# A gated 31-tap convolution: the gate's projection block ahead of the value's, its first tap on ScalarE, and the last two chunks' taps in the projection's banks

**Profiler page.** The page is one execution under the profiler, slowest core; times in us unless marked ns, Lnnn a source line. Parts: engine busy times, 40 slices in busy tenths (PEclk is TensorE's granted clock), DMA queues, the critical chain, the costliest instruction groups (busy, mean ns, idle before and its releaser), DMA issues.

```text
span 1828.3 us, 23079 instructions
## 1 busy us (share of the span) xinstructions
PE 1781.8 (97%) x9356; PEld 1416.5 (77%) x9356; DVE 1164.2 (64%) x1684; ACT 722.9 (40%) x1028; POOL 0.2 (0%) x4
## 2 busy tenths in 40 slices
PE   8999989999999999999999999999997999999999
PEld 6867768788888888766788888888763788888887
DVE  5866743777777444667767777533898767777521
ACT  4246514644434333345544444322222644444311
POOL 0000000000000000000000000000000000000000
PEclk9999979999999999999999999999999999999999
DMA  6221101323222223211232322233563222232222
GB/s 228 93 69 61 56 21 32 118 95 102 95 94 97 95 95 104 83 43 35 88 108 93 103 93 92 94 99 107 159 166 108 70 95 101 92 104 90 95 96 78
DMA packets 56090, 171.27 MB, mean 94 GB/s; under 512 B 7848, under 2 KB 8360, under 8 KB 55856
## 3 DMA queue, kind: packets, MB, share of 16 engines
q1 hardware_dynamic: 55984, 169.80, 29.0%
HBM read 159.02 MB, written 2.10 MB: 88 GB/s over the span
## 4 chain that ended last, share of the span: by engine, by line
PE 86%; DVE 9%; ACT 3%; issue 2%; DMA 0%; SPq 0%; DVEq 0%; ACTq 0%
PE bank L179 85%; DVE conf_y L1162 3%; DVE wl L1154 1%; ACT mixer_arena L727 1%; DVE mixer_arena L1154 1%; DVE mixer_arena L1162 1%; ACT wh L727 1%; PE bank L612 1%; DMA raw<-in_w_in 0%; DVE conf_pad L1154 0%; DVE conf_u L1154 0%; DVE conf_y L1159 0%; DVE conf_val L1154 0%; ACT L727 0%; DVE conf_gate L1154 0%
## 5 line engine op out<-in xcount | busy, mean ns | idle before, releaser
L179 PE MATMUL bank<-nh,wh 128*128 128x512 f32 x1520 | 604.3, 398 | 11.5 <-DVE nl L1162 8.3
L727 ACT ACTIVATE wh<-raw 128x1024 fp32r<-128x1024 f32 (+2 forms) x310 | 309.0, 998 | 743.1 <-PE bank L179 733.6
L179 PE MATMUL bank<-nh,wl 128*128 128x512 f32 x1520 | 595.2, 392 | 0.0
L179 PE MATMUL bank<-nl,wh 128*128 128x512 f32 x1520 | 595.0, 391 | 0.0
L1154 DVE TENSOR_TENSOR wl<-raw,wh 128x1024 fp32r<-128x1024 f32 (+2 forms) x310 | 355.5, 1147 | 252.0 <-ACT wh L727 251.0
L179 PEld LDWEIGHTS bank<-nh,wh 128*128 128x128 f32 x1520 | 287.3, 189 | 80.1 <-issue 10.7
L179 PEld LDWEIGHTS bank<-nl,wh 128*128 128x128 f32 x1520 | 287.5, 189 | 61.3 <-issue 2.9
L179 PEld LDWEIGHTS bank<-nh,wl 128*128 128x128 f32 x1520 | 287.4, 189 | 60.8
L179 PE MATMUL bank<-ff_yh,wh 128*128 128x512 f32 x528 | 205.4, 389 | 0.0
L179 PE MATMUL bank<-ff_yh,wl 128*128 128x512 f32 x528 | 205.4, 389 | 0.0
L179 PE MATMUL bank<-ff_yl,wh 128*128 128x512 f32 x528 | 205.4, 389 | 0.0
(11 more groups left out here) (181 smaller groups left out, 1431.8 us busy)
## 6 DMA issues: line engine op xcount, KB each, us to landing
raw<-in_ff_a_up SPq DMA_DIRECT2D x44, 512.0 KB, 3.4
raw<-in_ff_b_up SPq DMA_DIRECT2D x44, 512.0 KB, 3.5
raw<-in_ff_c_up SPq DMA_DIRECT2D x44, 512.0 KB, 3.5
raw<-in_w_in SPq DMA_DIRECT2D x32, 512.0 KB, 3.5
raw<-in_pw SPq DMA_DIRECT2D x24, 512.0 KB, 3.6
conf_shifted<-conf_pad SPq DMA_DIRECT2D x128, 66.0 KB, 2.7
raw<-in_even_in SPq DMA_DIRECT2D x16, 512.0 KB, 3.5
raw<-in_ff_a_down_a SPq DMA_DIRECT2D x8, 512.0 KB, 3.5
```

The source lines that it names most:

```text
L179: return e.matmul(out, lhsT, rhs, start=start, stop=stop, skip_group_check=True)
L727: return e.activation(out, in_, func, **kw).then_inc(n.give(sem), 1)
```

**Starting point.**

| what | value |
|---|---|
| median of 3 runs | 1828.79 us (1828.6 to 1828.89) |
| the profiled execution's own time | 1830.11 us |
| its span | 1828.3 us |
| TensorE busy, share of the span | 1781.8 us, 97% |
| VectorE busy | 1164.2 us, 64% |
| ScalarE busy | 722.9 us, 40% |
| granted TensorE clock, mean | 0.987 of full speed |
| VectorE busy in 1306 to 1386 us | 76.4 of 80 us |
| TensorE busy in the same stretch | 80 of 80 us |
| ScalarE busy in the same stretch | 16.8 of 80 us |
| TensorE busy, clock in 1386 to 1402 us | 8.17 of 16 us, 0.82 |
| shifted copies, from issue to landing, median of 128 | 2.7 us |

**Computes.**

```python
def conformer_conv(h, w_pw1, dw_w, dw_b, ln_g, ln_b, w_pw2):
    a, g = jnp.split(h @ w_pw1, 2, axis=-1)
    u = a * jax.nn.sigmoid(g)
    u = causal_dwconv(u, dw_w, dw_b)          # 31 taps, each channel by itself
    u = jax.nn.silu(layer_norm(u, ln_g, ln_b))
    return u @ w_pw2
```

**Change tried.** Three things change. The gate's block of the projection is computed ahead of the value's (the weights are laid out in that order); the gate is multiplied with `r` on VectorE after the sigmoid, and the value is no longer scaled into a buffer of its own: one multiplication reads its bank and writes `pad`. The first of VectorE's 11 taps, with the bias, becomes an ACTIVATE on ScalarE. The taps of chunks 6 and 7 go to banks 0 and 1 in place of 4 and 5. VectorE finishes a chunk four steps after its projection, ahead of its own taps, in place of three steps after it and behind them. The queue issues the shifted copies one weight load earlier in program order.

```diff
@@ -111,6 +111,8 @@
 
 GROUPS = 33 + 2 * DK + (2 * FC + DK) + 17 + 2 * DK + (2 * FC + DK) + 3 * DK + (2 * FC + DK)
 
+CONV_AT = GROUPS - (2 * FC + DK) - 3 * DK
+
 ROOT_COUNT = {0: 1, 1: 2, 3: 5, 4: 6, 5: 7}
 SMALL = 2 * P
 COMMON = 3 * DK * S + RAWS * BLK + 2 * RING * BLK + NCOLS + SMALL + 4 * S + DK + TB + 1
@@ -167,6 +169,11 @@
 
 def heads_view(t):
     return t.rearrange("p (h n) -> p h n", h=HEADS)
+
+
+def tap_bank(ch):
+
+    return 4 + ch % 2 if ch < DK - 2 else ch - (DK - 2)
 
 
 def tensor_program(c, m1, ff, m2, cf, e):
@@ -658,13 +665,15 @@
 
 
     def taps(ch):
-        q, i = ch % 2, ch % KEPT
+        i, out = ch % KEPT, tap_bank(ch)
         e.wait_ge(c.packed[i], 16 * (ch // KEPT + 1))
         e.wait_ge(c.shifted[i], 16 * SHIFT_LOADS * (ch // KEPT + 1))
         if 2 <= ch < 4:
             e.wait_ge(c.taps_used, ch - 1)
-        elif ch >= 4:
+        elif 4 <= ch < DK - 2:
             e.wait_ge(c.u_chunks, ch - 1)
+        elif ch >= DK - 2:
+            vacate(out)
         for m in range(PACKED):
             if ch == DK - 1 and m == PACKED - 1:
                 e.wait_ge(c.ln_sums, 1)
@@ -673,7 +682,7 @@
                 mm(bank[7][:, :], c.ones[:, :], cf.sum2, True, False)
             for j in range(4):
                 at_w = (4 * m + j) * 32
-                done = mm(bank[4 + q][32 * j:32 * j + 32, :], cf.packed[:, i, at_w:at_w + 32], cf.shifted[:, i, j, 4 * m:4 * m + S],
+                done = mm(bank[out][32 * j:32 * j + 32, :], cf.packed[:, i, at_w:at_w + 32], cf.shifted[:, i, j, 4 * m:4 * m + S],
                           m == 0, m == PACKED - 1)
         done.then_inc(n.give(c.taps_done), 1)
 
@@ -1106,10 +1115,15 @@
         feed()
         if ch == 0:
             root(4)
+        q = ch % 2
+        group()
+        act(cf.gate[:, q, :], cf.gate[:, q, :], ACT.Sigmoid, c.sigmoid_done)
         feed()
-        group(2)
-        q = ch % 2
-        act(cf.gate[:, q, :], cf.gate[:, q, :], ACT.Sigmoid, c.sigmoid_done)
+        group()
+        if ch >= KEPT:
+            e.wait_ge(c.taps_used if ch - KEPT < 2 else c.u_chunks, ch - KEPT + 1)
+        act(cf.y[:, ch % KEPT, :], cf.pad[:, q, TAPS_DW - 1:], ACT.Identity, c.first_tap,
+            scale=col(c, "dw", ch * TAPS_DW + TAPS_DW - 1), bias=col(c, "dw_b", ch))
         if ch == LAG + 1:
             e.wait_ge(c.pivot_done, 1)
             act(cf.pivot, bank[6][:, :], ACT.Copy, c.pivot_ready, scale=1.0 / P)
@@ -1740,17 +1754,15 @@
     def last_taps(ch):
 
         x, y = cf.pad[:, ch % 2, :], cf.y[:, ch % KEPT, :]
-        for tap in range(TAPS_DW - 1, 4 * PACKED - 1, -1):
-            w = col(c, "dw", ch * TAPS_DW + tap)
-            settle()
-            if tap == TAPS_DW - 1:
-                ts(y, x[:, tap:tap + S], w, ALU.mult, c.vec_step, col(c, "dw_b", ch), ALU.add)
-            else:
-                stt(y, x[:, tap:tap + S], w, y, ALU.mult, ALU.add, c.vec_step)
+        e.wait_ge(c.first_tap, ch + 1)
+        for tap in range(TAPS_DW - 2, 4 * PACKED - 1, -1):
+            if tap < TAPS_DW - 2:
+                settle()
+            stt(y, x[:, tap:tap + S], col(c, "dw", ch * TAPS_DW + tap), y, ALU.mult, ALU.add, c.vec_step)
 
     def finish(ch):
 
-        q, y = ch % 2, cf.y[:, ch % KEPT, :]
+        y = cf.y[:, ch % KEPT, :]
         if ch >= 2:
             settle()
             tt(y, y, cf.pivot, ALU.subtract, c.vec_step)
@@ -1767,7 +1779,7 @@
             settle()
             tt(cf.u[:, 1, :], y, cf.pivot, ALU.subtract, c.u_chunks)
         else:
-            tt(cf.u[:, ch, :], bank[4 + q][:, :], y, ALU.add, c.u_chunks)
+            tt(cf.u[:, ch, :], bank[tap_bank(ch)][:, :], y, ALU.add, c.u_chunks)
         if ch == DK - 1:
             return
         settle()
@@ -1786,25 +1798,24 @@
         arrive()
         if ch == 0:
             e.wait_ge(c.root_done, ROOT_COUNT[4])
-        scaled(cf.val[:, q, :], (2 * ch) % 4)
-        feed()
-        arrive()
-        scaled(cf.gate[:, q, :], (2 * ch + 1) % 4)
+        scaled(cf.gate[:, q, :], (2 * ch) % 4)
         feed()
         e.wait_ge(c.sigmoid_done, ch + 1)
+        tt(cf.gate[:, q, :], cf.gate[:, q, :], c.r[:, :], ALU.mult, c.vec_step)
+        if ch >= LAG + 1:
+            finish(ch - LAG - 1)
+        if ch >= LAG + 3:
+            add_square(ch - LAG - 2)
+        settle()
+        arrive()
         if ch >= 2:
             e.wait_ge(c.shifted[(ch - 2) % KEPT], 16 * SHIFT_LOADS * ((ch - 2) // KEPT + 1))
-        settle()
-        tt(cf.pad[:, q, TAPS_DW - 1:], cf.val[:, q, :], cf.gate[:, q, :], ALU.mult, c.conf_glu)
+        tt(cf.pad[:, q, TAPS_DW - 1:], bank[(2 * ch + 1) % 4][:, :], cf.gate[:, q, :], ALU.mult, c.evac)
+        feed()
         last_taps(ch)
-        if ch >= LAG:
-            finish(ch - LAG)
-        if ch >= LAG + 3:
-            add_square(ch - LAG - 2)
-    for ch in range(DK - LAG, DK - 1):
+    for ch in range(DK - LAG - 1, DK - 1):
         finish(ch)
-        add_square(ch - 2)
-    add_square(DK - 3)
+        add_square(ch - 1)
     add_square(DK - 2)
     finish(DK - 1)
     e.wait_ge(c.delta_square, 1)
@@ -1863,7 +1874,7 @@
         if ch >= KEPT:
             e.wait_ge(c.taps_done, ch - KEPT + 1)
         load(cf.packed[:, i, :], d["packed"][ch], c.packed[i])
-        e.wait_ge(c.conf_glu, ch + 1)
+        e.wait_ge(c.evac, CONV_AT + 2 * ch + 2)
         for j in range(4):
             for g in range(4):
                 load(cf.shifted[32 * g:32 * g + 32, i, j, :], cf.pad[32 * j:32 * j + 32, ch % 2, g:g + SHIFTED], c.shifted[i])
@@ -1899,7 +1910,7 @@
             load(m2.sums, d["even_sums"], c.even_ready)
             load(m2.causal, d["causal"], c.even_ready)
         for ch in range(DK):
-            if s == PIECE_AT[("pw1", 2 * ch + 1)] + 8:
+            if s == PIECE_AT[("pw1", 2 * ch + 1)] + 7:
                 shift(ch)
         raw(s)
     for k in range(DK):
@@ -1980,8 +1991,8 @@
 
         K = TAPS_DW - 1 + S
         one = ([P, S], F32)
-        own = arena(ctx, "conf", 0, shifted=([P, KEPT, 4, SHIFTED], F32), packed=([P, KEPT, PACKED * P], F32), val=([P, 2, S], F32),
-                    gate=([P, 2, S], F32), u=([P, DK, S], F32),
+        own = arena(ctx, "conf", 0, shifted=([P, KEPT, 4, SHIFTED], F32), packed=([P, KEPT, PACKED * P], F32), gate=([P, 2, S], F32),
+                    u=([P, DK, S], F32),
                     y=([P, KEPT, S], F32), pad=([P, 2, K], F32),
                     sum1=one, sum2=one, pivot=one, delta=one, rstd=one, mr=one, ring=([P, 3, S], F32))
         for name in ("sum1", "sum2", "pivot", "delta", "rstd", "mr"):
@@ -2088,7 +2099,7 @@
     d["f"] = narrow([(0, w[:, 3 * S:3 * S + AH])])
     d["wpool"] = np.ascontiguousarray(a["even_w_pool_2"][0].transpose(1, 0, 2))
     d["out_att"], d["out_pool"] = blocks(a["even_w_out_2"][0][:S]), blocks(a["even_w_out_2"][0][S:])
-    d["pw1"] = blocks(a["odd_w_pw1_2"][0], np.arange(2 * DK).reshape(2, DK).T.reshape(-1))
+    d["pw1"] = blocks(a["odd_w_pw1_2"][0], np.arange(2 * DK).reshape(2, DK)[::-1].T.reshape(-1))
     d["pw2"] = blocks(a["odd_w_pw2_2"][0])
     dw = a["odd_dw_w_2"][0][:4 * PACKED].reshape(PACKED, 4, DK, 4, 32)
     packed = np.zeros((DK, 4, 32, PACKED, 4, 32), np.float32)
```

More of the change, by code:

```diff
@@ L133 @@
  att_done att_hi att_low
- sigmoid_done conf_glu taps_done taps_used pivot_done pivot_ready
+ sigmoid_done first_tap taps_done taps_used pivot_done pivot_ready
  u_chunks u_square u_squared ln_sums ln_done delta_square delta_ready variance rstd_ready ln_scaled ln_silu ln_hi ln_low""".split()
```

**After the run.** New time over old: 0.9968, so close to no change.

The changed kernel takes 1822.08 us (median of 5 runs, 1819.86 to 1824.74) against 1828.79 us before: a ratio of 0.9968, 95% interval 0.9955 to 0.998.

The account below looks back on a forecast made before the run. VectorE's tail was taken to set the layer's end: its taps ending near 1394 us and a 12.3 us tail put the last addition near 1406.4, 5.3 us gained, forecasting 1823.4 us, 8 times in 10 between 1821.2 and 1825.6.

Parts of the forecast that it names:

- VectorE sets the end, and TensorE's long wait does not: Layer's end: VectorE's tail sets it; the 7.83 us wait for bank 4 goes, taps of chunk 6 end near 1395.2 us.
- The first tap moved to ScalarE: Before VectorE reads chunk 7's value: seven first taps moved to ScalarE take 7 x 0.547 = 3.8 us away.
- One finish fewer stands ahead of that point, about 2.1 us: Where VectorE reads chunk 7's value, some 7.6 us behind: one finish fewer ahead takes about 2.1 us away.
- With some new waits for the sigmoid: VectorE up to chunk 7's pad: new sigmoid waits leave the pad ending near 1385 in place of 1388.5 us.
- The tail of 12.3 us in place of 14.7: End of VectorE's taps to last addition into u: about 2.4 us less, without its two waits for TensorE.
- The way to a slower kernel: Projection: VectorE's waits inside each chunk, if over 2 us, starve TensorE; about 1833 us. Slower by over 0.2%: 0.04.
- The clock: Taps of chunk 7: they have time until the sums at about 1402 us, even if TensorE's clock falls for a part.

**Why the prediction was right, and which of its terms was not.**

The forecast was 1823.4 us, between 1821.2 and 1825.6; measured were 1822.08 us, from 1828.79. The main cause is the one it named: in the convolution layer before the change VectorE's own work sets when the last chunk is finished, and the change takes from that work. Its last multiplication into `pad` (the pad of chunk 7), which its last taps and the last copies wait for, came 5.80 us after TensorE had ended the projection, and comes 0.73 us after it now. In the traces the layer became 7.22 us shorter (from its first matmul to the second projection 139.67 us before, 132.45 after). By runs with one part of the change at a time, measured at the last addition into u, those 7.2 us are 1.73 for the banks alone, 2.15 for the new order on top of them, and 3.33 for the first tap on ScalarE as the last. Taken back alone from the changed kernel, the banks are worth 2.11 us, so the shares depend a little on the sequence. The forecast had 5.3 us at that point, 1.9 too few; the time still fell into its range.

- **VectorE sets the end, and TensorE's long wait does not: right.** Before, TensorE stood 7.83 us ahead of the taps of chunk 6. With only the banks changed that wait was gone, VectorE's taps still ended at 117.09 us behind the layer's start (before: 117.05), TensorE stood 6.05 us for the last copies in its place, and the last addition came only 1.73 us earlier.
- **The first tap moved to ScalarE: right in kind, net 3.33 us.** The prediction took 3.8 us for seven of them. With only the tap put back on VectorE its taps ended at 115.73 us in place of 112.40. Eight spacings of 0.58 us are 4.64; part of that does not arrive, because VectorE now catches up with the projection and waits for it: its waits in the layer are 7.7 us with the tap moved and 5.9 without. All of the gain is there when the ten taps of chunk 4 start (3.54 us earlier); the last three chunks add nothing to it. The prediction did not name this limit, and little is left under it: the pad of chunk 7 now comes 0.73 us behind TensorE's last piece. The Trainium skill, Perfetto Trace Analysis, Optimizing Scalar/DVE Operations, says that where VectorE is saturated offloading some work to ScalarE may make sense; the trace agrees: the tap costs 0.813 us there in place of 0.547, and pays, since ScalarE was busy for 16.8 of 80 us in a stretch where VectorE was busy for 76.4.
- **"One finish fewer stands ahead of that point, about 2.1 us": wrong.** This is the step that failed. It counted up to where VectorE takes up chunk 7, and what matters is the pad of chunk 7 behind it. Before the change the finishes of chunks 0 to 3 lie ahead of that pad, behind the previous chunks' taps; after it, the same four lie ahead of it, the last of them just in front of the pad. With finish put back behind the taps in the changed kernel VectorE's taps ended at 112.34 us, against 112.40: not 2.1 us later. That run could not have shown a gain, since its pad waits for TensorE's last piece; that there is none rests on the count of finishes in both traces.
- **"With some new waits for the sigmoid": wrong in direction.** These waits took 2.4 of the 5.9 us back at the pad of chunk 7 (forecast near 1385 in place of 1388.5 us). With the gate first the sigmoid runs while TensorE makes the value's piece; VectorE has no wait for it in the changed kernel, and one of 0.7 us, in chunk 0, before. The new order by itself (the change without the moved tap, against the banks alone) ends VectorE's taps 1.36 us earlier, although it puts one more addition of squares, 0.79 us, ahead of them. A gain of 2.1 us that is not there and a loss of 2.4 us that is not there nearly cancel. That was luck: with the 2.4 us alone taken off, and no finish credited, 3.2 us would have been forecast at the last addition in place of 5.3, where 7.21 were measured. What the sum lacked was a term for the new order itself, which brought 2.15 us. The end of those taps was forecast 3 us earlier and came 4.65 us earlier.
- **The tail of 12.3 us in place of 14.7, from the end of VectorE's taps to the last addition: right in size (12.17), its reason only in part.** It was put down wholly to VectorE's two waits for TensorE, 2.4 us with the banks changed. With the banks alone the tail was 12.96 us, 1.77 shorter: the wait of 1.57 us went, and that of 1.82 us became 1.52. The other 0.79 us is one addition of squares, which the new order makes ahead of the last taps.
- **The way to a slower kernel did not open.** It was that VectorE's waits inside each chunk would starve TensorE in the projection. TensorE had no wait there in the changed kernel (80 of 80 us busy between 1306 and 1386 us).
- **The clock.** The prediction allowed for a fall of it in the taps of chunk 7 and gave it no cost. With the change those taps wait 0.61 us and run at full clock. That the clock can fall later in this tail was not seen: a variant with finish behind VectorE's taps, and one more addition of squares behind its last sum, took 1826.22 us (the kernel before beside it: 1827.92), and its granted clock was 0.50 from 1400 to 1408 us. With only that addition moved ahead it took 1822.96 us (before beside it: 1829.02), and the granted clock was 1.00.

**What to carry to other kernels.**

When an engine is busy nearly all of a stretch that ends in a chain, cost a change by what it takes from that engine's work ahead of the chain's start, and count the pieces that lie ahead of that point in both programs before giving any of them a price. Moving work about ahead of that point takes nothing off the sum: the four finishes counted as one fewer were still four. Moving work from behind it to ahead of it pays where the engine has idle time ahead: 0.79 us of squares cost nothing there once VectorE waited for TensorE. Look too for how far the engine trails the next one, because the gain ends where it catches up: VectorE trailed TensorE's last piece by 5.80 us before and by 0.73 us after. An idle bottleneck that waits for a buffer may wait for something else as soon as the buffer is there; here TensorE, with its banks free, stood 6.05 us for the last copies. In a tail where a matmul engine gets small groups with waits between them, the order of small additions on another engine can cost several times their own length through the clock.

**What the runs showed of the hardware that was not expected.**

TensorE's clock fell to its lower level (granted 0.50, 1.2 GHz) in a tail whose waits were 2.10 us and less, in the variant with one more addition of squares there. After waits of 2.10 and 1.26 us with 1.13 us of matmuls between them, a pair of matmuls with the ones took 2.08 us in place of 1.12, and the clock stayed low over the next three groups; after waits of 1.84 and 0.47 us, in the variant with that addition moved ahead, it stayed at 1.00. This is one trace of each. Those lower groups added 0.95 + 0.88 us ahead of the last addition and 1.8 us behind it, to the 0.79 us of the addition that started it. The Trainium skill, Perfetto Trace Analysis, Matmul Optimizations, says that the matmul engine scales its power with utilization and that matmuls should run back to back in batches. The first of these traces agrees, with 0.50; the second kept 1.00 although its groups did not run back to back.

The times of the changed kernel spread by 5 to 6 us while its layer repeats within 0.02 us (124.57 and 124.58 us at the last addition in two traces). The 1.73 us of the banks alone were plain in the marks of one trace and not clear in the times of ten runs (ratio 0.9994, 0.9984 to 1.0004).
